# Moving key sums, a query projection and the carried total inside the decay stage of a hybrid attention block

## The chip, the cores and the metric

The kernel runs on the 8 cores of one Trainium2 chip. Each core runs the same program on its own 256 of the 2048 tokens, without talking to the others. The metric is the device time of one execution in microseconds (us), taken on the slowest core; lower is better.

## The reference

One layer of a streaming encoder with two mixers, joined by sigmoid gates. Branch A is gated linear attention in chunks of 64 tokens with a learned decay per channel; branch B is sliding-window attention with sinks. The part that the change touches is branch A:

```python
h = rmsnorm(x, g_pre[layer])
proj = jnp.einsum('btd,de->bte', h, w_in[layer])
(q_a, k_a, v_a, lr_a, z_a, q_b, k_b, v_b, z_b, m_a, m_b) = split_cols(proj)

decay_logit = jnp.einsum('btr,rk->btk', lr_a, w_decay_up[layer]) + b_decay_up[layer]
log_a = jax.nn.log_sigmoid(decay_logit.astype(jnp.float32)) / GLA_TAU
...
# per chunk of 64 tokens, inside gla_mixer
b = jnp.cumsum(g_, axis=1)
b_last = b[:, -1]
k_dec = k_ * jnp.exp(b_last[:, None] - b)
S = S * jnp.exp(b_last)[..., None] + jnp.einsum('bchk,bchv->bhkv', k_dec, v_)
o = jnp.einsum('bchk,bhkv->bchv', q_, S)
```

D_MODEL is 1024, the four heads of branch A have 128 key and 256 value channels. The state S that a core starts from depends on all tokens before its own.

## The kernel before

**What a core computes.** A core has two tiles of 128 tokens of its own (`NT` = 2), and fourteen tiles before them (`NPRE` = 14) that count only through the starting state of branch A. Activations and weights are kept in float32; each is split into a high and a low part, and a product is made of three matmuls, high by high, low by high and high by low (`three`). ScalarE (ACT) makes the high part, VectorE (DVE) or GpSimd (POOL) the low part (raw minus high). A projection of 1024 inputs to 512 outputs for both own tiles, a chunk, is 2 halves x 2 tiles x 12 matmuls of 128x128 by 128x512. The weights come in halves of 1 MB into a ring of four slots (`NRING`, `w_raw`, `w_hi`, `w_lo`); half n goes into slot n % 4 once half n - 4 was read.

**What sets the order.** A list, `PLAN`, names every job of TensorE (PE) with its PSUM banks. Every engine walks the same list, each issuing its own share of every job in that order; semaphores tie them together. `INSIDE` holds jobs that PE runs in the middle of a projection, after as many of its four steps as `INSIDE_AFTER` says. `HI_BEFORE` and `LO_BEFORE` say ahead of which job ACT and DVE split a half of the weights; by default that is the projection before.

**The decay stage** takes the middle of the program. It is a loop over 16 token tiles, s = 0 to 15, the own two first. Jobs of a step on PE:

- `K s` (function `keys`, with `lr s` inside it): keys of the tile (24 matmuls) and its low-rank decay input. It reads `pre_t_hi` and, for its last third, `pre_t_lo`.
- `sf s-1` (`decay_sums`): two matmuls that sum the decay logs of the tile before, from `la_hi` and `la_lo`. For the earlier tiles row 0 of the logs holds the total carried on from the nearer tiles, so the steps form a chain.
- `lg s` (`decay_logits`): one matmul from `lrk` and `wup` that gives the decay logits.
- `M q` (`key_sums`): 12 matmuls that add up decayed keys (`kd_hi`, `kd_lo`) times token rows (`row_hi`, `row_lo`) in four banks. q = 0 to 13 is the first half of the columns, 14 to 27 the second.

The chain behind `lg s` is: DVE adds the bias (L1396), takes the absolute value (L1399); ACT takes Exp and Ln (L1066, L1067); DVE makes the log `la` (L1403); ACT makes `la_hi` (L1071), then overwrites its row 0 with the carried total (L1079); DVE makes `la_lo` (L1406), then its row 0 (L1411). Only then may `sf s` start on PE. In between DVE turns the sums of the step before into decayed keys (`decay_keys`, L1247 and L1249) and carries the total on (`carry_on`, L1233). POOL makes `kd_lo`, `row_lo` and `pre_t_lo`, all on L1498.

Before the change `M q` runs in step q + 5 (q = s - 3 - `NT`), and behind the last step PE runs M 11, `sf 15`, M 12, M 14, M 13. The query projection of branch A (`qA`, one chunk) runs after all key sums, between the gate projection `zA` and the first half of the values, `vA 0`. Its results `q_own` are first read by `QA`, behind `vA 0`.

Of the kernel before, what the change touches and what calls it, by code (L numbers as in the profile page):

```python
# [15 lines left out]
P = 128  # L16
# [3 lines left out]
NT = TOK // P  # L20
NPRE = (SEQ - TOK) // P
# [31 lines left out]
def plan(*job, banks):  # L53
    PLAN.append((job, banks))
# [43 lines left out]
plan("M", NPRE - 3, banks=PASS[0])  # L98
plan("sf", NSTEP - 1, banks=(P1,))
plan("M", NPRE - 2, banks=PASS[0])  # L100

plan("M", NPRE, banks=PASS[1])
plan("M", NPRE - 1, banks=PASS[0])
for _q in range(NPRE + 1, 2 * NPRE):
    plan("M", _q, banks=PASS[1])

plan("zA", 0, banks=(M0, M1))
plan("qA", 0, banks=(M2, M3))
# [24 lines left out]
          ("yB", 1): [("lr", YB_STEP), ("K", YB_STEP), ("sf", YB_STEP - 1), ("lg", YB_STEP)],  # L133
          ("mA", 0): [("GO", 0), ("UP", 2), ("UP", 3)], ("mA", 1): [("OA", 0), ("OA", 1)],
# [4 lines left out]
INSIDE_AFTER = {("yB", 0): 1, ("out", 0): 1, ("zB", 0): NT + 1}  # L139
# [21 lines left out]
NRING = 4  # L161

# [20 lines left out]
for _job, _hi, _lo in (  # L183
        (("qB", 0), (None, None), (START, None)),
# [6 lines left out]

        (("zA", 0), (("M", NPRE + 2), ("M", NPRE + 5)), (("M", NPRE + 2), ("M", NPRE + 5))),
# [52 lines left out]
def build(nc, xt, xn, w, wd, wlr, pos, cols, rows, mats, out):  # L245
# [4 lines left out]
    with ExitStack() as ctx:  # L250
# [49 lines left out]
        ktw = b_mem.tile("ktw", [P, 2 * NT, P], f32)  # L300
        prob_at = pre_t_at + 8 * K1
# [16 lines left out]
        q_own = [a_mem.tile(f"q_own{t}", [P, QK], f32) for t in range(NT)]  # L318
# [92 lines left out]
        row_hi_ok, row_lo_ok, row_used = sem("row_hi_ok"), sem("row_lo_ok"), sem("row_used")  # L411
        t_hi_ok, mt_hi_ok = sem("t_hi_ok"), sem("mt_hi_ok")
# [90 lines left out]
        def piece(tiles, n, k):  # L503

            t = tiles[n % NRING]
# [7 lines left out]
        def _(sp):  # L513
# [3 lines left out]
            def load_half(n):  # L517
                if n >= NRING:
                    wait_half_read(sp, n - NRING)
                go(w_raw[n % NRING][:, :, :], w[n], w_in[n % NRING])  # L520

# [42 lines left out]
            for job, _ in PLAN:  # L564
# [12 lines left out]
                for n in used:  # L577
                    if n + NRING < len(HALVES):
                        load_half(n + NRING)
# [25 lines left out]
        def _(pe):  # L605
# [18 lines left out]
            def project_chunk(job, toks, state_banks=None, turn_kind=None):  # L624
# [5 lines left out]
                for step, (half, t) in enumerate(order):  # L630
                    n = chunk_halves(job)[half]
                    r = n % NRING
# [89 lines left out]
            def keys(job):  # L722
# [181 lines left out]
        def _(act):  # L904
# [10 lines left out]
            def split_half(n):  # L915

                if n:

                    act.wait_ge(w_in[n % NRING], 16 * (n // NRING + (1 if n % NRING else 0)))
                parts = split_parts(n)  # L920
                if parts:
                    for k, g in parts:
                        if n == 0 and k % (KT // 2) == 0:
                            act.wait_ge(first_in[2 * k // KT], 16)
                        ins = A(piece(w_hi, n, k), piece(w_raw, n, k), ACT.Copy, scale=g)  # L925
                        if n == 0:
# [36 lines left out]
            for job, banks in PLAN:  # L963
# [99 lines left out]
                elif kind == "lg":  # L1063
# [83 lines left out]
        def _(dve):  # L1147
# [10 lines left out]
            def split_half(n):  # L1158
# [107 lines left out]
            for job, banks in PLAN:  # L1266
# [115 lines left out]
                elif kind == "lg":  # L1382
# [240 lines left out]
```

## Time and profile before

| | |
|---|---|
| median of 2 runs | 497.85 us (496.89 to 498.81) |
| the profiled execution | 497.63 us |
| its span on the slowest core (core 7) | 495.9 us |
| spans of the eight cores | 489.3 to 495.9 us |
| PE busy on core 7 | 465.8 us, 94% of the span |
| DVE, ACT, POOL busy | 317.6, 271.5, 112.5 us |
| HBM traffic per core | 71.60 MB read, 147 GB/s |

The span runs from a core's first to its last instruction; 497.63 - 495.9 = 1.7 us of the time lie outside it. PE busy means that a matmul is in flight. The granted clock is the TensorE clock that the chip allows, as a share of the full 2.4 GHz; over the whole span it was 0.987 on core 7.

### The profile page before, as it was taken

The page shows a single profiled execution, that of the slowest core. Times are in us where ns is not written, and L with a number is a line of the kernel's source. Part 1 is how long each engine was busy: PE and PEld are TensorE (multiplying, and loading weights), DVE is VectorE, ACT ScalarE, POOL GpSimd, SP SyncE. Part 2 cuts the span into 40 slices and gives each one's busy share as a digit, 9 for nine tenths or more (in the row PEclk, how much of TensorE's full clock was granted, in tenths as well). Part 3 has the DMA queues.
Part 4 walks back from the last instruction along what each step waited for, and adds up shares of the span by engine and source line. Part 5 has one row for each costly group of instructions (what it writes and reads, how often), then busy time and mean ns, then how long its engine had stood idle before and what let it go on. Part 6 is the DMA issues. An engine that isn't in the chain of part 4 may idle for free. (4 is left out here: it accounts for less than half of the span.)

```text
span 495.9 us, 6823 instructions; the slowest of 8 cores (489.3 to 495.9 us)
## 1 busy us (share of the span) xinstructions
PE 465.8 (94%) x2548; PEld 384.5 (78%) x2548; DVE 317.6 (64%) x522; ACT 271.5 (55%) x500; POOL 112.5 (23%) x77
## 2 busy tenths in 40 slices
PE   1799799999999998999999979999999999999995
PEld 1787688777778886888888868888888887788884
DVE  5888858877755567776767670622652448796753
ACT  4674769977555445555555542824463355346451
POOL 0105301121012345544554434551000000000020
PEclk9999899999989999999999998999999999999998
DMA  7989845397801331222122151330553443329502
GB/s 191 326 270 286 308 179 203 97 318 259 305 1 42 126 130 66 92 81 82 65 82 89 44 213 39 110 105 2 196 186 109 146 167 118 140 86 309 217 26 86
DMA packets 17169, 73.10 MB, mean 147 GB/s; under 512 B 2160, under 2 KB 2416, under 8 KB 12016
## 3 DMA queue, kind: packets, MB, share of 16 engines
q1 hardware_dynamic: 17136, 72.66, 43.0%
q8 instruction: 21, 0.34, 0.3%
q14 instruction: 12, 0.10, 0.1%
HBM read 71.60 MB, written 1.05 MB: 147 GB/s over the span
## 5 line engine op out<-in xcount | busy, mean ns | idle before, releaser
L1167 DVE SCALAR_TENSOR_TENSOR w_lo<-w_raw,col_s,w_hi 128x512 fp32r<-128x512 f32 (+1 forms) x136 | 98.7, 789 | 32.4 <-ACT w_hi L925 32.1
L611 PE MATMUL bank<-w_hi,own_hi 128*128 128x512 f32 (+1 forms) x240 | 94.1, 392 | 3.2 <-DVE w_lo L1167 2.2
L925 ACT ACTIVATE w_hi<-w_raw,col_s 128x512 fp32r<-128x512 f32 (+1 forms) x136 | 85.0, 707 | 20.7 <-DMA w_raw<-in_w 20.7
L611 PE MATMUL bank<-w_lo,own_hi 128*128 128x512 f32 (+1 forms) x240 | 92.1, 384 | 0.0
L611 PE MATMUL bank<-w_hi,own_lo 128*128 128x512 f32 (+1 forms) x240 | 90.2, 385 | 0.0
L611 PEld LDWEIGHTS bank<-w_hi,own_hi 128*128 128x128 f32 x240 | 45.4, 189 | 13.6 <-DVE w_lo L1167 2.9
L611 PEld LDWEIGHTS bank<-w_lo,own_hi 128*128 128x128 f32 x240 | 45.4, 189 | 9.0
L611 PEld LDWEIGHTS bank<-w_hi,own_lo 128*128 128x128 f32 x240 | 45.3, 189 | 8.2
L1498 POOL TENSOR_TENSOR row_lo<-row_raw,row_hi 128x512 fp32r<-128x512 f32 x28 | 37.3, 1336 | 59.4 <-ACT row_hi L954 59.4
L611 PE MATMUL bank<-w_hi,pre_t_hi 128*128 128x512 f32 x112 | 45.6, 407 | 0.0
L1498 POOL TENSOR_TENSOR pre_t_lo<-pre_t_raw,pre_t_hi 128x1024 fp32r<-128x1024 f32 x14 | 34.0, 2428 | 48.6 <-ACT pre_t_hi L946 48.6
L611 PE MATMUL bank<-w_lo,pre_t_hi 128*128 128x512 f32 x112 | 44.6, 398 | 0.0
L611 PE MATMUL bank<-kd_hi,row_hi 128*128 128x512 f32 x112 | 44.4, 397 | 0.0
L611 PE MATMUL bank<-kd_hi,row_lo 128*128 128x512 f32 x112 | 44.4, 396 | 0.0
L611 PE MATMUL bank<-kd_lo,row_hi 128*128 128x512 f32 x112 | 44.1, 394 | 0.0
L1548 POOL TENSOR_TENSOR end_raw<-end_raw,gpost 128x512 f32<-128x512 f32 x2 | 2.6, 1286 | 142.2 <-ACT end_raw L1144 142.2
L954 ACT ACTIVATE row_hi<-row_raw 128x512 fp32r<-128x512 f32 x28 | 17.4, 624 | 22.5 <-DMA row_raw<-in_xn 22.5
L611 PE MATMUL bank<-w_hi,pre_t_lo 128*128 128x512 f32 x112 | 28.9, 400 | 0.0
L611 PEld LDWEIGHTS bank<-kd_lo,row_hi 128*128 128x128 f32 x112 | 21.4, 191 | 4.7
L611 PEld LDWEIGHTS bank<-w_hi,pre_t_hi 128*128 128x128 f32 x112 | 21.7, 193 | 4.3
L611 PEld LDWEIGHTS bank<-kd_hi,row_lo 128*128 128x128 f32 x112 | 21.5, 192 | 4.6
L611 PEld LDWEIGHTS bank<-w_lo,pre_t_hi 128*128 128x128 f32 x112 | 21.7, 193 | 4.3
(204 smaller groups left out, 863.5 us busy)
## 6 DMA issues: line engine op xcount, KB each, us to landing
w_raw<-in_w SPq DMA_DIRECT2D x40, 1024.0 KB, 6.1
pre_stat<-in_xn SPq DMA_DIRECT2D x14, 512.0 KB, 7.9
pre_t_raw<-in_xt SPq DMA_DIRECT2D x14, 512.0 KB, 3.3
row_raw<-in_xn SPq DMA_DIRECT2D x28, 256.0 KB, 2.6
x_stat<-in_xn SPq DMA_DIRECT2D x3, 512.0 KB, 20.6
w_raw<-in_w SPq DMA_DIRECT2D x2, 512.0 KB, 7.8
own_raw<-in_xt SPq DMA_DIRECT2D x2, 512.0 KB, 11.1
x_end<-in_xn SPq DMA_DIRECT2D x2, 512.0 KB, 7.9
```

What stands on the lines that cost most here:

```text
L611: return nc.tensor.matmul(dst, weights, moving, start=start, stop=stop)
L925: ins = A(piece(w_hi, n, k), piece(w_raw, n, k), ACT.Copy, scale=g)
L954: A(row_hi[q % NROW][:, :], row_raw[q % NROW][:, :], ACT.Copy).then_inc(row_hi_ok, 1)
L1167: ins = STT(piece(w_lo, n, k), piece(w_raw, n, k), g, as_f32(piece(w_hi, n, k)), ALU.mult, ALU.subtract)
L1498: return TT(dst, src, as_f32(high), ALU.subtract)
L1548: TT(e, e, gpost[:, half_cols(0)], ALU.mult).then_inc(norm_ok, 1)
```

## The change

It has three parts.

1. In the loop `M q` moves from step q + 5 to step q + 4, so step 4 has one as well, and M 11 is in step 15.
2. `qA` moves from behind `zA` to behind the last step. PE runs three of its four steps, then `sf 15`, then the fourth, and then M 12 to M 27 in plain order. Its weights are split inside the loop: ACT splits two of the four pieces of a half in each of M 1, M 2 (first half), M 4 and M 5 (second), DVE does its share in M 2, M 3, M 5 and M 6 (`IN_STEPS`, `split_pair`). So that these weights can be there, the ring's slots are dealt out anew behind `kA` (`SLOT`, `BEFORE_IN_SLOT`): `qA` goes where `yB 1` was, `zA` where the key weights were. `q_own` gets the space of a `soft`, `la_lo`, `la_hi` set.
3. Row 0 of the log: DVE copies it away (`first_row`), copies the total over it in the log's own tile, and then high and low part are made of the whole tile, with one instruction each.

```diff
-    if _s - 2 > NT:
-        plan("M", _s - 3 - NT, banks=PASS[0])
-plan("M", NPRE - 3, banks=PASS[0])
+    if _s >= NT + 2:
+        plan("M", _s - 2 - NT, banks=PASS[0])
 plan("sf", NSTEP - 1, banks=(P1,))
+plan("qA", 0, banks=(K0, D0))
 plan("M", NPRE - 2, banks=PASS[0])
-
-plan("M", NPRE, banks=PASS[1])
 plan("M", NPRE - 1, banks=PASS[0])
-for _q in range(NPRE + 1, 2 * NPRE):
+for _q in range(NPRE, 2 * NPRE):
...
 plan("zA", 0, banks=(M0, M1))
-plan("qA", 0, banks=(M2, M3))
...
+          ("qA", 0): [("sf", NSTEP - 1)],
...
+for _n in range(len(HALVES)):
+    if _n < KEPT + 4:
+        SLOT[_n], _prior = _n % NRING, _n - NRING
+    else:
+        SLOT[_n] = (_n + 2) % NRING
+        _prior = {KEPT + 4: KEPT + 2, KEPT + 5: KEPT + 3, KEPT + 6: KEPT, KEPT + 7: KEPT + 1}.get(_n, _n - NRING)
...
+    for _o in range(2):
+        IN_STEPS["hi", ("M", 1 + 3 * _part + _o)] = (_n, 2 * _o)
+        IN_STEPS["lo", ("M", 2 + 3 * _part + _o)] = (_n, 2 * _o)
...
+            def split_pair(n, k0):
+
+                act.wait_ge(w_in[SLOT[n]], 16 * (LOADS[n] - (0 if SLOT[n] else 1)))
+                for k, g in split_parts(n)[k0:k0 + 2]:
+                    ins = A(piece(w_hi, n, k), piece(w_raw, n, k), ACT.Copy, scale=g)
+                ins.then_inc(w_hi_ok if k0 else pair_hi_ok, 1)
...
-                    ins = A(la_hi[s % 3][:, :], la[s % 2][:, :], ACT.Copy)
-                    if s >= NT:
-
-                        link(ins)
-                        if s == NT:
-                            act.wait_ge(total_ok, 1)
-                        else:
-                            wait_taken(act, ("sf", s - 1), P1)
-                        ins = A(la_hi[s % 3][0:1, :], total[0:1, :], ACT.Copy)
-                    ins.then_inc(la_hi_ok, 1)
+                    A(la_hi[s % 3][:, :], la[s % 2][:, :], ACT.Copy).then_inc(la_hi_ok, 1)
...
+                for k, g in split_parts(n)[k0:k0 + 2]:
+                    ins = STT(piece(w_lo, n, k), piece(w_raw, n, k), g, as_f32(piece(w_hi, n, k)), ALU.mult,
+                              ALU.subtract)
...
-                    TT(total[0:1, :], bank[P1][0:1, :], la[s % 2][0:1, :], ALU.add).then_inc(empty[P1], 1)
+                    TT(total[0:1, :], bank[P1][0:1, :], first_row[0:1, :], ALU.add).then_inc(empty[P1], 1)
...
+                    ins = STT(a[:, :], a[:, :], 0.0, e[:, :], ALU.min, ALU.subtract)
+                    if s >= NT:
+                        link(ins)
+                        link(V.tensor_copy(first_row[0:1, :], a[0:1, :]))
+                        if s > NT:
+                            wait_taken(dve, ("sf", s - 1), P1)
+                        ins = V.tensor_copy(a[0:1, :], total[0:1, :])
+                    ins.then_inc(log_ok, 1)
...
-                    if s >= NT:
-                        if s > NT:
-                            wait_taken(dve, ("sf", s - 1), P1)
-                        link(ins)
-                        ins = TT(la_lo[s % 3][0:1, :], total[0:1, :], as_f32(la_hi[s % 3][0:1, :]), ALU.subtract)
-                    ins.then_inc(la_lo_ok, 1)
+                    TT(la_lo[s % 3][:, :], a[:, :], as_f32(la_hi[s % 3][:, :]), ALU.subtract).then_inc(la_lo_ok, 1)
```

**DVE inside a step.** First before the change, from L1403 of one step to L1396 of the next, then after it the same stretch in step 6 (M 2). The numbers behind names are buffers; `w_lo_53` is the first half of the query weights.

```order
L1403 SCALAR_TENSOR_TENSOR la_200<-la_200,soft_202 128x512
L1406 TENSOR_TENSOR la_lo_203<-la_200,la_hi_204 128x512
L1411 TENSOR_TENSOR la_lo_203<-total,la_hi_204 1x512
L1380 TENSOR_TENSOR lrk_214<-bank,lrk_214 32x128
L1396 SCALAR_TENSOR_TENSOR la_201<-bank,rs,b_decay 128x512
```

```order
L1439 SCALAR_TENSOR_TENSOR la_199<-la_199,soft_201 128x512
L1442 COPY first_row<-la_199 1x512
L1445 COPY la_199<-total 1x512
L1449 TENSOR_TENSOR la_lo_202<-la_199,la_hi_203 128x512
L1210 SCALAR_TENSOR_TENSOR w_lo_53<-w_raw_52,col_s,w_hi_54 128x512 x2
L1416 TENSOR_TENSOR lrk_215<-bank,lrk_215 32x128
L1432 SCALAR_TENSOR_TENSOR la_200<-bank,rs,b_decay 128x512
```

Two copies have come in ahead of `la_lo`, its row instruction has gone, and in M 2, M 3, M 5 and M 6 two pieces of a weight half stand between `la_lo` and `lrk`, on which `lg` of the next step waits.

**ACT inside a step.** The same place on ScalarE, before, and after in step 6.

```order
L1071 ACTIVATE la_hi_204<-la_200 128x512
L1079 ACTIVATE la_hi_204<-total 1x512
L954 ACTIVATE row_hi_84<-row_raw_76 128x512
L1053 ACTIVATE lrk_214<-bank 64x128
L946 ACTIVATE pre_t_hi<-pre_t_raw 128x1024
```

```order
L1102 ACTIVATE la_hi_203<-la_199 128x512
L985 ACTIVATE row_hi_85<-row_raw_77 128x512
L963 ACTIVATE w_hi_54<-w_raw_52,col_s 128x512 x2
L1084 ACTIVATE lrk_215<-bank 64x128
L977 ACTIVATE pre_t_hi<-pre_t_raw 128x1024
```

The row instruction has gone, and in M 1, M 2, M 4 and M 5 two pieces of weights stand ahead of `lrk` and `pre_t_hi`.

**PE around the last decay sums.** Before: end of M 11, `sf 15`, start of M 12. After: the third step of `qA`, `sf 15`, the start of the fourth.

```order
L611 MATMUL bank<-kd_hi_129,row_hi_87 128x512
L611 MATMUL bank<-kd_hi_129,row_lo_83 128x512
L611 MATMUL bank<-kd_lo_115,row_hi_87 128x512
L611 MATMUL bank<-la_hi_204,mat 128x512
L611 MATMUL bank<-la_lo_203,mat 128x512
L611 MATMUL bank<-kd_hi_130,row_hi_84 128x512
```

```order
L635 MATMUL bank<-w_hi_57,own_hi 128x512
L635 MATMUL bank<-w_hi_57,own_lo 128x512
L635 MATMUL bank<-w_lo_56,own_hi 128x512
L635 MATMUL bank<-la_hi_203,mat 128x512
L635 MATMUL bank<-la_lo_202,mat 128x512
L635 MATMUL bank<-w_hi_57,own_hi 128x512
```

PE issues as many instructions as before; one block of key sums and the projection have changed places.

## Rows read from the trace of the kernel before

**Rows 1.** The page, part 1: busy us, share of the span, instructions.

```profile
PE 465.8 (94%) x2548; PEld 384.5 (78%) x2548; DVE 317.6 (64%) x522; ACT 271.5 (55%) x500; POOL 112.5 (23%) x77
```

**Rows 2.** Waits of PE, core 7: us in total, times, longest.

```profile
PE bank L611 <- DVE w_lo L1167: 12.4, 3, 10.1
PE bank L611 <- DVE la_lo L1411: 4.5, 2, 2.9
```

**Rows 3.** Timeline, two waits of PE: start, us, instruction, idle before.

```profile
188.12 0.50 PE L611 MATMUL bank<-la_hi,mat 128*128 128x512 f32 x1 [1.64 <-DVE la_lo L1411]
...
297.62 0.50 PE L611 MATMUL bank<-la_hi,mat 128*128 128x512 f32 x1 [2.88 <-DVE la_lo L1411]
...
298.18 0.62 PE L611 MATMUL bank<-kd_hi,row_hi 128*128 128x512 f32 x1
...
301.59 0.40 PE L611 MATMUL bank<-kd_lo,row_hi 128*128 128x512 f32 x1
```

**Rows 4.** Windows around that wait: stretch, length, busy, granted clock.

```profile
297.60:301.60 4.00, 3.98 (x11) 3.13 (x12) 1.18 (x2) 2.67 (x4) 2.55 (x3) 0.57 0.00 0
```

**Rows 5.** Chain that ended last: start, us, what; 84 matmuls in a row.

```profile
471.29 19.07 PE bank L611 x84
```

**Rows 6.** Timeline of an undisturbed step, s = 13 to 14.

```profile
268.85 0.40 PE L611 MATMUL bank<-wup,lrk 96*128 96x512 f32 x1
...
272.58 1.40 DVE L1403 SCALAR_TENSOR_TENSOR la<-la,soft 128x512 f32<-128x512 f32 x1
...
274.01 0.64 ACT L1071 ACTIVATE la_hi<-la 128x512 fp32r<-128x512 f32 x1 [1.65 <-DVE la L1403]
...
274.68 0.63 ACT L1079 ACTIVATE la_hi<-total 1x512 fp32r<-1x512 f32 x1
...
275.22 0.62 ACT L954 ACTIVATE row_hi<-row_raw 128x512 fp32r<-128x512 f32 x1
275.34 0.69 DVE L1406 TENSOR_TENSOR la_lo<-la,la_hi 128x512 fp32r<-128x512 f32 x1 [1.36 <-ACT la_hi L1079]
...
275.91 1.29 POOL L1498 TENSOR_TENSOR row_lo<-row_raw,row_hi 128x512 fp32r<-128x512 f32 x1 [2.48 <-ACT row_hi L954]
...
276.14 1.60 DVE L1411 TENSOR_TENSOR la_lo<-total,la_hi 1x512 fp32r<-1x512 f32 x1
...
276.88 1.05 ACT L946 ACTIVATE pre_t_hi<-pre_t_raw 128x1024 fp32r<-128x1024 f32 x1
277.77 0.29 DVE L1380 TENSOR_TENSOR lrk<-bank,lrk 32x128 fp32r<-32x128 f32 x1
278.00 2.40 POOL L1498 TENSOR_TENSOR pre_t_lo<-pre_t_raw,pre_t_hi 128x1024 fp32r<-128x1024 f32 x1 [0.80 <-ACT pre_t_hi L946]
...
278.41 0.39 PE L611 MATMUL bank<-la_hi,mat 128*128 128x512 f32 x1
...
278.87 0.40 PE L611 MATMUL bank<-wup,lrk 96*128 96x512 f32 x1
```

**Rows 7.** Timeline, DVE's weight pieces beside POOL in the second pass of key sums.

```profile
316.89 1.34 POOL L1498 TENSOR_TENSOR row_lo<-row_raw,row_hi 128x512 fp32r<-128x512 f32 x1 [1.66 <-ACT row_hi L954]
316.99 1.78 DVE L1167 SCALAR_TENSOR_TENSOR w_lo<-w_raw,col_s,w_hi 128x512 fp32r<-128x512 f32 x1
318.19 1.74 POOL L1498 TENSOR_TENSOR row_lo<-row_raw,row_hi 128x512 fp32r<-128x512 f32 x1
```

**Rows 8.** Lines of DVE, 198 to 288 us: count, busy, mean ns of one.

```profile
L1249 DVE CAST kd_hi<-kd_f 128x512 fp32r<-128x512 f32 x9 | 3.8, 427 | 0.3
```

**Rows 9.** Timeline, the tail of the decay stage and the start of the late projections.

```profile
288.88 0.40 PE L611 MATMUL bank<-wup,lrk 96*128 96x512 f32 x1
...
300.34 1.28 POOL L1498 TENSOR_TENSOR kd_lo<-kd_f,kd_hi 128x512 fp32r<-128x512 f32 x1 [1.22 <-DVE kd_hi L1249]
...
346.63 5.39 DVE L1167 SCALAR_TENSOR_TENSOR w_lo<-w_raw,col_s,w_hi 128x512 fp32r<-128x512 f32 x8 [1.76 <-ACT w_hi L925]
...
354.43 0.69 ACT L1006 ACTIVATE th_a<-bank,half_rs 128x512 f32<-128x512 f32 x1 [2.03 <-PE bank L611]
```

More of the change, by code:

```diff
@@ L136 @@
 HELD = [job for jobs in INSIDE.values() for job in jobs]
-INSIDE_AFTER = {("yB", 0): 1, ("out", 0): 1, ("zB", 0): NT + 1}
+INSIDE_AFTER = {("yB", 0): 1, ("out", 0): 1, ("zB", 0): NT + 1, ("qA", 0): NT + 1}
 FILL = {}
@@ L161 @@
 NRING = 4
+KEPT = HALF_OF["kA"]
+SLOT, BEFORE_IN_SLOT, LOADS = {}, {}, {}
+for _n in range(len(HALVES)):
[4 more added lines that the diff above has]
+        _prior = {KEPT + 4: KEPT + 2, KEPT + 5: KEPT + 3, KEPT + 6: KEPT, KEPT + 7: KEPT + 1}.get(_n, _n - NRING)
+    BEFORE_IN_SLOT[_n] = _prior
+    LOADS[_n] = 1 if _prior < 0 else LOADS[_prior] + 1
+AFTER_IN_SLOT = {_a: _n for _n, _a in BEFORE_IN_SLOT.items() if _a >= 0}
 WITH_SIN, WITH_EXP_TANH, WITH_EXP_LN, WITH_SQRT = (
@@ L197 @@
         HI_BEFORE[_n], LO_BEFORE[_n] = _h or HI_BEFORE[_n], _l or LO_BEFORE[_n]
+IN_STEPS = {}
+for _part, _n in enumerate(chunk_halves(("qA", 0))):
+    del HI_BEFORE[_n], LO_BEFORE[_n]
+    for _o in range(2):
+        IN_STEPS["hi", ("M", 1 + 3 * _part + _o)] = (_n, 2 * _o)
+        IN_STEPS["lo", ("M", 2 + 3 * _part + _o)] = (_n, 2 * _o)
 STAT_JOBS = [("qB", 0), ("qB", 1), ("zB", 0), ("SC", 2), ("SC", 3), ("mB", 0), ("mB", 1), ("yB", 0)]
@@ L300, in build @@
         ktw = b_mem.tile("ktw", [P, 2 * NT, P], f32)
+        first_row = tile("first_row", [P, QK], f32, mt_at + 5 * K1 + 512)
         prob_at = pre_t_at + 8 * K1
@@ L317, in build @@
         oa = [a_mem.tile(f"oa{t}", [P, D], f32) for t in range(NT)]
-        q_own = [a_mem.tile(f"q_own{t}", [P, QK], f32) for t in range(NT)]
         qat = [a_mem.tile(f"qat{t}", [P, HEADS_A, P], f32) for t in range(NT)]
@@ L343, in build @@
             at = mem.take(2 * K1)
+            if n == 1:
+                q_own = [tile(f"q_own{t}", [P, QK], f32, at + 2 * K1 * t) for t in range(NT)]
             soft.append(tile(f"soft{n}", [P, QK], f32, at))
@@ L411, in build @@
         row_hi_ok, row_lo_ok, row_used = sem("row_hi_ok"), sem("row_lo_ok"), sem("row_used")
+        pair_hi_ok = sem("pair_hi_ok")
         t_hi_ok, mt_hi_ok = sem("t_hi_ok"), sem("mt_hi_ok")
@@ L503, in piece @@
         def piece(tiles, n, k):
-            t = tiles[n % NRING]
+            t = tiles[SLOT[n]]
             if HALVES[n][0] == "kv":
@@ L518, in load_half @@
                 if n >= NRING:
-                    wait_half_read(sp, n - NRING)
-                go(w_raw[n % NRING][:, :, :], w[n], w_in[n % NRING])
+                    wait_half_read(sp, BEFORE_IN_SLOT[n])
+                go(w_raw[SLOT[n]][:, :, :], w[n], w_in[SLOT[n]])
             def load_stat(n):
@@ L577, in _ @@
                 for n in used:
-                    if n + NRING < len(HALVES):
-                        load_half(n + NRING)
+                    if n in AFTER_IN_SLOT:
+                        load_half(AFTER_IN_SLOT[n])
                 if job == ("qB", 0):
@@ L631, in project_chunk @@
                     n = chunk_halves(job)[half]
-                    r = n % NRING
+                    r = SLOT[n]
                     if step == INSIDE_AFTER.get(job, NT):
@@ L730, in products @@
                 def products(part, w_part, kt):
-                    r = (n + kt // KH) % NRING
+                    r = SLOT[n + kt // KH]
                     return mm(dst[:, :], toks[part][:, kt, :], (w_hi, w_lo)[w_part][r][:, kt % KH, :],
@@ L930, in split_half @@
                 else:
-                    ins = A(flat(w_hi[n % NRING][:, :, :]), flat(w_raw[n % NRING][:, :, :]), ACT.Copy,
+                    ins = A(flat(w_hi[SLOT[n]][:, :, :]), flat(w_raw[SLOT[n]][:, :, :]), ACT.Copy,
                             scale=half_scale(n))
                 ins.then_inc(w_hi_ok, 1)
+            def split_pair(n, k0):
+                act.wait_ge(w_in[SLOT[n]], 16 * (LOADS[n] - (0 if SLOT[n] else 1)))
+                for k, g in split_parts(n)[k0:k0 + 2]:
+                    ins = A(piece(w_hi, n, k), piece(w_raw, n, k), ACT.Copy, scale=g)
+                ins.then_inc(w_hi_ok if k0 else pair_hi_ok, 1)
             def split_own(t):
@@ L1097, in _ @@
                         split_rows(n)
+                    if ("hi", job) in IN_STEPS:
+                        split_pair(*IN_STEPS["hi", job])
                     if q % NPRE == NPRE - 1:
@@ L1173, in split_half @@
                 else:
-                    r = n % NRING
+                    r = SLOT[n]
                     ins = STT(flat(w_lo[r][:, :, :]), flat(w_raw[r][:, :, :]), half_scale(n),
@@ L1177, in split_half, with split_pair @@
                 ins.then_inc(w_lo_ok, 1)
+            def split_pair(n, k0):
+                if k0:
+                    dve.wait_ge(w_hi_ok, n)
+                else:
+                    dve.wait_ge(pair_hi_ok, chunk_halves(("qA", 0)).index(n) + 1)
+                for k, g in split_parts(n)[k0:k0 + 2]:
+                    ins = STT(piece(w_lo, n, k), piece(w_raw, n, k), g, as_f32(piece(w_hi, n, k)), ALU.mult,
+                              ALU.subtract)
+                if k0:
+                    ins.then_inc(w_lo_ok, 1)
             def rstd(total, scale, dst):
@@ L1419, in _ @@
                     q = job[1]
+                    if ("lo", job) in IN_STEPS:
+                        split_pair(*IN_STEPS["lo", job])
                     if q % NPRE == NPRE - 1:
```

3 lines of the change are left out of this document (removed), and 1 row of the table START.

## The prediction

> **What bounds the kernel now.** I read the busy shares first: PE is busy 94% of the span [rows 1], and the change issues the same PE instructions, only in another order. So it can win no more than PE's idle time and what that idle time does to the clock. Next I read who PE waits for [rows 2]: 10.1 us of one wait is the start-up, which the change leaves alone; what it can reach is the wait for `la_lo`, 4.5 us in two pieces. The timeline places them [rows 3]. One, 1.64 us, is in step 4, the only one late in the loop without key sums behind `lg`. The other, 2.88 us, is ahead of `sf 15`, where only M 10 and M 11 stand between the last logits and their sums. Third, behind the second wait the clock is low: the window from 297.6 to 301.6 shows 0.57 granted [rows 4], a mix of 2.4 and 1.2 GHz. From 298.18 to 301.59 PE issues 8 matmuls, 0.426 us apart [rows 3]; at full clock they are 19.07 / 84 = 0.227 us apart [rows 5].
>
> Last, I read one ordinary step on all engines [rows 6]. PE repeats it every 278.87 - 268.85 = 10.02 us without a wait, but the other engines are close behind. `la_lo` is done at 276.14 + 1.60 = 277.74 and its sums go out at 278.41. `lrk` is done at 278.06 and its product goes out at 278.87. These reserves, 0.7 and 0.8 us, are what the added work of the change meets.
>
> **Part 1, key sums a step sooner.** Step 4 gets a block of 12 matmuls, 12 x 0.227 = 2.72 us, in front of the wait of 1.64 us. M 0 needs `kd_lo` and `row_lo` of steps that are over by then, so the wait goes: -1.64. The other steps keep their 10 us.
>
> **Part 2a, the query projection around `sf 15`.** Before, the chain from the product of `lg 15` at 288.88 to the sums at 297.62 takes 8.74 us [rows 3, 9]. After, M 11 (2.72) and three steps of `qA` (36 x 0.227 = 8.17) fill 10.9 us of PE, so the wait of 2.88 us goes, with 2.2 us to spare even if the chain is no shorter. With it goes the slow stretch: 8 x (0.426 - 0.227) = 1.59. M 13 needs the last `kd_lo`, done at 300.34 + 1.28 = 301.62 [rows 9], some 3.4 us behind the sums; 12 matmuls of `qA` and 12 of M 12, 5.4 us, lie between. Sum of 2a: -4.47.
>
> **Part 2b, what follows.** `qA` no longer separates `zA` from `vA 0`. The split that used to be `qA`'s at that place is done at 346.63 + 5.39 = 352.02, when PE is still at `zA` until 354.43 [rows 9]; `vA 0` takes over that place with the same count of pieces, so I cost it at 0. If this cover failed, PE would wait for part of 5.4 us. On SP's queue the loads behind `qA` stand ahead of the row load of M 12; the second waits for the end of `qA`, but the row load waits for the end of M 12, which is later. A row has three key sums, 8.2 us, to arrive and be split: 0.
>
> **Part 3, the total.** ACT loses 0.63 us a step. DVE loses L1411, which took 1.60 since it started while POOL ran: POOL's `row_lo` ended at 277.20, L1411 0.54 later [rows 6]. DVE gains two copies. No copy of one row in SBUF is in the trace. The nearest row is the cast of 128x512, 0.43 [rows 8]; L1079 shows that one row takes as long as 128 (0.63 against 0.64 [rows 6]). I take 0.43 each; the bounds are 0.29, the `lrk` row, and 0.69, the `la_lo` row. On the scale of [rows 6]: `la` ends at 273.98, the copies at 274.90, `la_hi` at 275.57, `la_lo` runs from 275.60 to 276.29. That is 1.45 us sooner than 277.74, though no PE wait hangs on it in ordinary steps: 0.
>
> The Trainium skill (VectorE: DVE Perf Modes, Mode 2x_2P) says that a float32 copy from SBUF to SBUF can move two elements a cycle by taking both read ports. Estimate from its 0.96 GHz: 0.27 us for 512 elements, and 0.42 with the fixed 150 cycles that the page's errata section measured, which agrees with the cast's 0.43. By 0.27 alone both copies would end 0.3 us sooner, which bears on the tie below.
>
> **Part 2c, the pieces of query weights inside the steps.** This is where the change can lose. In M 2, M 3, M 5 and M 6 DVE does two pieces, A and B, between `la_lo` and `lrk`. Alone a piece costs 5.39 / 8 = 0.67 [rows 9]; two of them and `lrk` (0.29) behind 276.29 would end at 277.9, in time for 278.87. But DVE and POOL do not run these instructions at once. The piece at 316.99 began 0.10 us behind a `row_lo` at 316.89 that ended at 318.23, and ended at 318.77, 0.54 later; the next POOL instruction, at 318.19, took 1.74 instead of 1.29 [rows 6, 7]. They take turns, one whole instruction each.
>
> Put into the step: `row_hi` starts 0.54 behind `la_hi`, at 275.47, ends at 276.09; `row_lo` runs from 276.16 to 277.45. A starts at 276.27, 0.1 too late, waits, and ends at 278.00. At 278.00 POOL also asks for its 2.40 us of `pre_t_lo` [rows 6]. If B is first, it ends at 278.67 and `lrk` at 278.96, a loss of 0.2. If POOL is first, B ends at 280.4 + 0.54 = 280.94, `lrk` at 281.25, and PE has lost about 2.4.
>
> Which of them comes first depends on the step before. In M 2 and M 5 ACT also has two pieces (at `la_hi`'s 0.63 each) ahead of `lrk` and `pre_t_hi`, which puts `pre_t_lo` some 0.5 us later. There B is first, and PE loses some tenths; I take 0.6 for M 2 and 0.3 for M 5. That late `pre_t_lo` then holds DVE's L1399 in the next step, so `la_lo` and A come 0.3 to 0.5 us later, while in M 3 and M 6 ACT has no pieces and POOL asks at its usual time. There POOL is first: 2 x 2.4 = 4.8. Sum of 2c: +5.7, bounds 0 (no long turn, the short losses inside the reserve) and 2 x 2.7 + 1.4 = 6.8. In M 1 and M 4, ACT pieces alone, `lrk` is late by 0.5 us of 0.8: 0.
>
> A rule of the Trainium skill speaks against this part: SBUF, State Buffer, section "SBUF: two separate sides", says that the port pair shared by VectorE and GpSimd is locked for a whole instruction and the loser blocks fully, for two SBUF inputs too. [rows 7] agrees: 1.78 us for a piece of 0.67. By the other reading, a shared bandwidth, the pieces would stretch a little and end before 278.9, and part 2c would cost nothing.
>
> **Sum.** -1.64 - 4.47 + 5.7 = -0.4. From the profiled execution (497.63, its span 495.9 and 1.7 outside) that gives 497.2, and the median of the runs, 497.85, is 0.2 above it, so both give the same forecast: 497.2 us, a gain and a loss of 6 us each that cancel.
>
> **Rivals.**
> - No long turns: 497.63 - 6.1 = 491.5. For it: undisturbed, A ends and POOL asks at the same 278.00, so 0.3 us (shorter copies) turns the order. Against: the disturbance from ACT goes the other way, and POOL won with 0.10 us in [rows 7].
> - One long turn, in M 3 only, as M 5 follows steps that have relaxed: 497.63 - 6.1 + 2.4 + 0.6 = 494.5.
> - Slower than before: the two long turns stop PE, and the clock falls behind each as it fell behind the 2.88 us wait. Price 1.59 each: 497.2 + 3.2 = 500.4. For it: the same slow stretch in [rows 3, 4]. Against: the stop would be 2.4, shorter than the 2.88 for which the trace shows it. It decides once a stop is as harmful as the one of 2.88 us.
> - The change doesn't do what it says: the wait for `sf 15` stays because ACT or DVE reach it late. PE has 10.9 us of work against 8.74, so I give it no chance of its own.
>
> **How the numbers follow.** Forecast 0.42, no long turns 0.25, one 0.15, slower with the clock 0.18. The likeliest case alone, by its bounds, is 496.0 to 498.3. The range takes in all cases: the lowest is 491.5 less 0.7 for the spread of runs, 490.8; the highest is 500.4, with 0.6 for the upper bound of 2c, 501.0. A change of 2%, 10 us, is about what a measurement of this kernel can tell from no change. No case reaches it: 487.9 would need more than all idle time named, 507.8 four such stalls with the clock. Faster 0.02, same 0.96, slower 0.02.
>
> **What would show it.** In the profile after: no PE wait of 1.64 in step 4 nor ahead of `sf 15`, and no slow stretch there; `la_lo` in one instruction of 0.69; PE waits for `lrk` of about 2.4 us in the steps behind M 3 and M 6, with a weight piece of some 2.9 us on DVE just before. The forecast is wrong if B comes ahead of `pre_t_lo` there, if the copies take much under 0.43, or if new waits open in the late projections.

## The result, and the profile after

The changed kernel takes 499.95 us, the median of 36 runs (the kernel before 497.92 us over 35 runs). The ratio is 1.0038, 95% interval 1.0027 to 1.0049: 2 us slower, less than the 2% that count as a change. The forecast was 497.2 us, slightly faster. Executions in which one die ran at a lower clock are in no ratio and in none of the experiments' times; of the experiment with key sums alone only one was undisturbed, so it has a time and no ratio.

The profiled execution took 501.0 us, its slowest core, core 1, 499.2. The page's busy shares answer to [rows 1]; PE works as long as before, DVE and ACT a little less.

```profile
PE 466.8 (93%) x2548; PEld 385.4 (77%) x2548; DVE 316.1 (63%) x536; ACT 261.7 (52%) x486; POOL 111.7 (22%) x77
```

PE's waits on core 1, over the whole span: us in total, times, longest. They answer to [rows 2].

```profile
PE bank L635 <- DVE w_lo L1191: 11.8, 3, 9.3
PE bank L635 <- DVE lrk L1416: 7.3, 4, 2.4
...
PE bank L635 <- DVE la_lo L1449: 0.5, 1, 0.5
```

The wait for `la_lo` has gone but for 0.5 us outside the loop. A wait for `lrk` has come. Between 150 and 320 us, the decay stage with all its key sums of the first pass, it is the only one, three times (the fourth, 1.5 us, stands ahead of that stretch):

```profile
PE bank L635 <- DVE lrk L1416: 5.8, 3, 2.4
```

The timeline gives the places, in answer to [rows 3]. The two sums for which PE waited before, `sf 4` behind step 4 at 189.13 and `sf 15` at 310.92, now start with no idle time in brackets. Between them stand the three new waits, ahead of the `lg` behind M 2, M 3 and M 6.

```profile
189.13 0.39 PE L635 MATMUL bank<-la_hi,mat 128*128 128x512 f32 x1
...
210.90 0.50 PE L635 MATMUL bank<-wup,lrk 96*128 96x512 f32 x1 [1.12 <-DVE lrk L1416]
...
223.53 0.50 PE L635 MATMUL bank<-wup,lrk 96*128 96x512 f32 x1 [2.35 <-DVE lrk L1416]
...
258.03 0.50 PE L635 MATMUL bank<-wup,lrk 96*128 96x512 f32 x1 [2.38 <-DVE lrk L1416]
...
310.92 0.39 PE L635 MATMUL bank<-la_hi,mat 128*128 128x512 f32 x1
```

What happens on the other engines in the step with M 3 is in the next rows, to be read beside [rows 6]. `row_lo` starts on POOL 0.04 us ahead of DVE's two weight pieces (L1210). POOL asks for `pre_t_lo` at 220.16 and has it in 2.45 us, so it hardly waited. The two pieces take 4.57 us instead of 1.4, `lrk` ends at 223.47, and PE has stood for 2.35 us.

```profile
216.42 0.41 DVE L1442 COPY first_row<-la 1x512 f32<-1x512 f32 x1
...
216.87 0.41 DVE L1445 COPY la<-total 1x512 f32<-1x512 f32 x1
...
217.98 0.69 DVE L1449 TENSOR_TENSOR la_lo<-la,la_hi 128x512 fp32r<-128x512 f32 x1 [0.70 <-ACT la_hi L1102]
...
218.55 1.29 POOL L1537 TENSOR_TENSOR row_lo<-row_raw,row_hi 128x512 fp32r<-128x512 f32 x1 [2.71 <-ACT row_hi L985]
218.59 4.57 DVE L1210 SCALAR_TENSOR_TENSOR w_lo<-w_raw,col_s,w_hi 128x512 fp32r<-128x512 f32 x2
...
220.16 2.45 POOL L1537 TENSOR_TENSOR pre_t_lo<-pre_t_raw,pre_t_hi 128x1024 fp32r<-128x1024 f32 x1 [0.32 <-ACT pre_t_hi L977]
...
223.19 0.28 DVE L1416 TENSOR_TENSOR lrk<-bank,lrk 32x128 fp32r<-32x128 f32 x1
```

The clock answers to [rows 4]. The two windows behind the long waits, then one in the undisturbed part of the loop; the granted clock is the third number from the end.

```profile
223.50:227.50 4.00, 3.97 (x11) 3.20 (x12) 3.36 (x6) 1.35 (x2) 0.75 (x1) 0.62 0.00 0
257.90:261.90 4.00, 3.87 (x10) 3.08 (x11) 3.33 (x7) 1.35 (x2) 0.65 (x1) 0.59 0.00 1
290.00:300.00 10.00, 10.00 (x56) 8.28 (x55) 6.43 (x10) 3.95 (x8) 3.89 (x3) 1.00 0.08 26
```

0.62 and 0.59 are mixes of 2.4 and 1.2 GHz. Behind each long wait stand up to 8 matmuls at 0.43 us from start to start instead of 0.23. All eight cores have both waits (2.35 to 2.38 us); counting stretches of five or more such matmuls, they follow 14 of the 16. (An expectation below says 13.)

**The account.** PE's waits in the decay stage were 1.64 + 2.88 = 4.52 us and are 1.12 + 2.35 + 2.38 = 5.85: +1.33. Slow matmuls, over all cores, were 42 and are 94; at 0.2 us each and shared by 8 cores, that is 1.05 us before and 2.35 after: +1.3. Together +2.6, with +1.3 to +2.4 measured by the interval.

### The profile page after: what moved, and what is told of

It is laid out like the page before. It is cut to its first block and busy times, and to the rows that moved or that the text cites. A ratio compares the mean times of both kernels' runs of the same rounds, so it can differ in the third digit from the quotient of the medians.

```text
span 499.2 us, 6809 instructions; the slowest of 8 cores (493.3 to 499.2 us)
## 1 busy us (share of the span) xinstructions
PE 466.8 (93%) x2548; PEld 385.4 (77%) x2548; DVE 316.1 (63%) x536; ACT 261.7 (52%) x486; POOL 111.7 (22%) x77
## 3 DMA queue, kind: packets, MB, share of 16 engines
HBM read 71.60 MB, written 1.05 MB: 146 GB/s over the span
## 5 line engine op out<-in xcount | busy, mean ns | idle before, releaser
L1191 DVE SCALAR_TENSOR_TENSOR w_lo<-w_raw,col_s,w_hi 128x512 fp32r<-128x512 f32 (+1 forms) x128 | 92.2, 783 | 31.5 <-ACT w_hi L949 31.4
L949 ACT ACTIVATE w_hi<-w_raw,col_s 128x512 fp32r<-128x512 f32 (+1 forms) x128 | 80.0, 704 | 16.2 <-DMA w_raw<-in_w 16.0
L635 PE MATMUL bank<-w_hi,pre_t_hi 128*128 128x512 f32 x112 | 44.6, 398 | 0.0
L1102 ACT ACTIVATE la_hi<-la 128x512 fp32r<-128x512 f32 x16 | 10.1, 633 | 36.3 <-DVE la L1445 34.8
L1097 ACT ACTIVATE soft<-soft 128x512 f32<-128x512 f32 x16 | 10.1, 633 | 32.6 <-DVE soft L1435 32.6
L1537 POOL TENSOR_TENSOR kd_lo<-kd_f,kd_hi 128x512 fp32r<-128x512 f32 x14 | 18.0, 1289 | 35.7 <-DVE kd_hi L1285 35.7
```

Of the source, the lines that this page charges most:

```text
L635: return nc.tensor.matmul(dst, weights, moving, start=start, stop=stop)
L1097: link(A(soft[s % 3][:, :], soft[s % 3][:, :], ACT.Exp, scale=-1.0))
L1102: A(la_hi[s % 3][:, :], la[s % 2][:, :], ACT.Copy).then_inc(la_hi_ok, 1)
L1191: ins = STT(piece(w_lo, n, k), piece(w_raw, n, k), g, as_f32(piece(w_hi, n, k)), ALU.mult, ALU.subtract)
L1537: return TT(dst, src, as_f32(high), ALU.subtract)
```

## The experiments

All changes are in `kernel`; line numbers are each kernel's own. Where two experiments are compared, both ratios are to the kernel before.

### Part 3 alone, and part 1 alone

The first experiment is the kernel before with the hunks of part 3 and nothing else:

```diff
+                        link(V.tensor_copy(first_row[0:1, :], a[0:1, :]))
+                        if s > NT:
+                            wait_taken(dve, ("sf", s - 1), P1)
+                        ins = V.tensor_copy(a[0:1, :], total[0:1, :])
...
-                        ins = A(la_hi[s % 3][0:1, :], total[0:1, :], ACT.Copy)
```

> The kernel before with part 3 alone: the total is copied into the log's own tile by DVE. My theory: la_lo is ready 1.45 us sooner in every step, which ordinary steps don't need, but the two waits of before do: 1.64 becomes about 0.2 and 2.88 about 1.4, and the slow stretch of the clock behind the second (1.6) may go. That is 2.9 to 4.5 us less than before, ratio 0.991 to 0.994. Rival: DVE's two copies a step fill up its queue, lrk comes later and PE waits there; then the time is that of before or more.

Measured: 494.46 us, ratio 0.9914 (0.9884 to 0.9944). The wait in step 4 is gone, and the one ahead of `sf 15` is 1.44 or 1.45 us on all cores. The timeline of its core 7, and the window behind that wait:

```profile
294.56 0.50 PE L612 MATMUL bank<-la_hi,mat 128*128 128x512 f32 x1 [1.45 <-DVE la_lo L1405]
```

```profile
294.60:298.60 4.00, 3.43 (x14) 2.51 (x14) 0.03 (x1) 1.16 (x3) 1.53 (x2) 1.00 0.54 193
```

The clock stays at 1.00 behind 1.45 us, where it fell behind 2.88. So part 3 by itself is worth 4 us, out of 1.64 + 1.43 of wait and the slow stretch. The second experiment is the kernel before with part 1:

```diff
-    if _s - 2 > NT:
-        plan("M", _s - 3 - NT, banks=PASS[0])
-plan("M", NPRE - 3, banks=PASS[0])
+    if _s >= NT + 2:
+        plan("M", _s - 2 - NT, banks=PASS[0])
```

> The kernel before with part 1 alone: key sums one step sooner. My theory: the wait of 1.64 in step 4 goes, but the block of key sums (2.72) that covered the last chain is gone too, so the wait ahead of the last sums grows from 2.88 to about 5.6, with a slow stretch at least as long: 1 to 2 us slower than before. Rival: the last wait is set by something other than the chain from the last logits, and part 1 alone gains 1.6 us.

Measured: 499.36 us in one execution. The wait in step 4 is gone, and ahead of `sf 15` PE waits about the sum of the old wait and the 12 matmuls of M 11 that have left the place, 2.88 + 2.72 = 5.60:

```profile
PE bank L610 <- DVE la_lo L1410: 5.6, 1, 5.6
```

A slow stretch stands behind it on all eight cores. Part 1 needs part 2's projection in the place that it empties.

### POOL held back: do the long turns cost what the sum says?

The changed kernel, with `pre_t_lo` kept behind DVE's pieces in M 3 and M 6:

```diff
+                    if job in (("K", 8), ("K", 11)):
+                        pool.wait_ge(w_lo_ok, chunk_halves(("qA", 0))[job[1] == 11])
                     pool.wait_ge(pre_hi_ok, i + 1)
```

> The changed kernel, with one wait added on POOL in steps 8 and 11: pre_t_lo starts only when DVE has done both weight pieces. Theory of turns: the two waits of PE for lrk of 2.35 us shrink to about 0.5 each and the slow clock behind them goes, 6 us less than the changed kernel and 4 less than before. Rival (ACT's own pieces make lrk late, or the pieces are simply too much work for DVE): the waits stay at 2.3, and the time is that of the changed kernel, 2 us over before.

Measured: ratio 0.9925 (0.9891 to 0.996), against 1.0038 for the changed kernel, 5.6 us apart. The long waits are gone; what is left, on its core 2, are four short ones, 1.10 and 0.91 us behind M 2 and M 5, and 0.23 behind M 3 and M 6:

```profile
PE bank L635 <- DVE lrk L1416: 2.5, 4, 1.1
```

No slow stretch is left. Less wait by 5.85 - 2.5 = 3.3 us, and 2.35 us of slow clock gone, make 5.7. The two long turns and the clock behind them are the whole loss, and more.

### Part 3 undone in the changed kernel

```diff
+                    if s >= NT:
...
+                        ins = A(la_hi[s % 3][0:1, :], total[0:1, :], ACT.Copy)
...
-                        link(V.tensor_copy(first_row[0:1, :], a[0:1, :]))
...
+                        ins = TT(la_lo[s % 3][0:1, :], total[0:1, :], as_f32(la_hi[s % 3][0:1, :]), ALU.subtract)
```

> The changed kernel with part 3 undone. My prediction took part 3 as worth nothing. Theory of turns: la_lo is done 1.45 us later, so A ends later against POOL in every step with pieces: waits of 2.4 to 3.2 in all four, some 10 us instead of 5.8, and 4 to 8 us more than the changed kernel with the clock. Rival (part 3 is off every path): the time of the changed kernel.

Measured: 494.94 us, ratio 0.9934 (0.9912 to 0.9955). It was to be slower; it is 5 us faster than the changed kernel. PE's waits, on its core 6, are 0.89 behind M 2 and M 5 and 0.66 behind M 3 and M 6:

```profile
PE bank L635 <- DVE lrk L1425: 3.1, 4, 0.9
```

My theory of the order of DVE and POOL fell here. DVE and POOL in M 2 and in M 3 of that kernel:

```profile
206.88 1.61 DVE L1456 TENSOR_TENSOR la_lo<-total,la_hi 1x512 fp32r<-1x512 f32 x1
208.42 1.40 DVE L1219 SCALAR_TENSOR_TENSOR w_lo<-w_raw,col_s,w_hi 128x512 fp32r<-128x512 f32 x2
```

```profile
206.65 1.30 POOL L1545 TENSOR_TENSOR row_lo<-row_raw,row_hi 128x512 fp32r<-128x512 f32 x1 [2.47 <-ACT row_hi L985]
208.98 3.09 POOL L1545 TENSOR_TENSOR pre_t_lo<-pre_t_raw,pre_t_hi 128x1024 fp32r<-128x1024 f32 x1 [1.04 <-ACT pre_t_hi L977]
...
219.44 3.56 POOL L1545 TENSOR_TENSOR pre_t_lo<-pre_t_raw,pre_t_hi 128x1024 fp32r<-128x1024 f32 x1 [0.56 <-ACT pre_t_hi L977]
```

POOL asks at 208.98, before the second piece has begun, and again at 219.44, 0.08 us into the first piece at 219.36. Both times DVE's two pieces go through undisturbed (1.40 us), and POOL waits: 3.09 and 3.56 us for work of 2.40. It is so in all four steps of all eight cores. Turns, one instruction each, would have put POOL between the pieces.

### Who comes first?

Two kernels ask what decides. In the first, the changed kernel with the total's copy, piece A of M 3 and M 6 is held back by a wait until `row_lo` is done, so that it isn't itself blocked when POOL asks:

```diff
+                        if q in (3, 6):
+                            before = [j for j, _ in PLAN[:PLAN.index((job, banks)) + 1]]
+                            dve.wait_ge(row_lo_ok, sum(len(row_split(j)) for j in before if j[0] in ("lg", "M")
+                                                       and not (j[0] == "lg" and j[1] < 2)))
                         split_pair(*IN_STEPS["lo", job])
```

> The changed kernel, but in M 3 and M 6 DVE waits for POOL's row_lo before it starts piece A, instead of starting 0.04 us behind it and being held. A then starts some 0.1 us behind the end of row_lo, and POOL asks for pre_t_lo some 0.2 to 0.3 us into A, about as before. Theory 1 (the long turn comes from how the two meet when A itself was held: POOL gets in only behind a held piece, as in the kernel without the total's copy, where it lost to B when A was not held): B comes first, pre_t_lo takes about 3.5 us instead of 2.45, lrk ends some 1.5 us sooner, PE's waits in M 3 and M 6 shrink from 2.35 to 0.4 to 0.9 us, no slow stretch stands behind them, and the kernel is 5 to 7 us faster than the changed one: ratio to before 0.990 to 0.995. Theory 2 (whoever asked first comes next once A is done): POOL asks while A runs and B is issued later, so POOL is first again, PE's waits stay at 2.2 to 2.6 us with slow stretches behind them, and the ratio is 1.002 to 1.006.

Measured: ratio 1.0075 (1.0048 to 1.0102), waits of 2.57 to 2.61 us on every core, slow stretches behind 14 of 16. Theory 1 falls, POOL is first again (its core 6):

```profile
219.51 3.52 DVE L1210 SCALAR_TENSOR_TENSOR w_lo<-w_raw,col_s,w_hi 128x512 fp32r<-128x512 f32 x2 [1.20 <-POOL row_lo L1541]
```

```profile
219.78 2.70 POOL L1541 TENSOR_TENSOR pre_t_lo<-pre_t_raw,pre_t_hi 128x1024 fp32r<-128x1024 f32 x1 [0.30 <-ACT pre_t_hi L977]
```

This wait had put a break of 1.20 us in front of piece A. In the kernel without the total's copy DVE had none: the row instruction L1456 and both pieces follow on each other. The second kernel puts a break into that one, and nothing else:

```diff
                     if ("lo", job) in IN_STEPS:
+                        dve.wait_ge(la_lo_ok, q + NT + 3)
                         split_pair(*IN_STEPS["lo", job])
```

> The changed kernel with part 3 undone, where B always came ahead of pre_t_lo although POOL had asked, and where DVE now waits for the end of its own row instruction (la_lo L1456) before it issues piece A in M 2, M 3, M 5 and M 6. A so starts some 0.1 us later and not on the heels of a held instruction. Theory 1 (POOL loses to a DVE instruction when DVE has run without a break since it was itself held by POOL): with the break POOL is next behind A in M 2 and M 5, where it asks 0.4 to 0.5 us into A; pre_t_lo takes 2.4 to 2.6 us there instead of 3.09, B some 2.9 us instead of 0.73, and PE waits 2.5 to 3.2 us ahead of lg 7 and lg 10, with slow stretches. In M 3 and M 6 POOL asks before A starts and takes its turn ahead of A; PE waits about 2.3 to 2.6. The time goes to about that of the kernel before or above, 497 to 502. Theory 2 (the break does not matter, something else in the order of the instructions decides): B stays first in M 2 and M 5, the waits there stay at 0.9 to 1.1 us, and the time stays within 4 us of the version without the break, some 495 to 499.

Measured: 500.46 us in one run. DVE and POOL in M 2 of its core 6, to be laid beside the rows above:

```profile
205.94 1.62 DVE L1456 TENSOR_TENSOR la_lo<-total,la_hi 1x512 fp32r<-1x512 f32 x1
207.59 3.50 DVE L1219 SCALAR_TENSOR_TENSOR w_lo<-w_raw,col_s,w_hi 128x512 fp32r<-128x512 f32 x2
```

```profile
208.04 2.50 POOL L1546 TENSOR_TENSOR pre_t_lo<-pre_t_raw,pre_t_hi 128x1024 fp32r<-128x1024 f32 x1 [1.03 <-ACT pre_t_hi L977]
```

L1456 ends at 207.56 and the first piece starts at 207.59, where without the wait it started 0.07 before that end. By this 0.1 us POOL is first: `pre_t_lo` takes 2.50, the pieces 3.50, and PE waits 3.10 behind M 2 and 2.86 behind M 5, on all eight cores, with a slow stretch each time. Theory 1 forecast this for M 2 and M 5: the break matters. In M 3 and M 6 it missed: no long wait came there; POOL asks for `pre_t_lo` in M 3 only at 222.28, after both pieces, which I put down to the long wait in the step before.

A simpler rival is that the break only changed how early POOL asks, from 0.17 to 0.30 us before the recorded end of the first piece. The traces speak against it. In the twelve traces, all cores, between 195 and 345 us, POOL asked 403 times at least 0.07 us before the recorded end of a piece that had another right behind it and was served next (242 of these with 0.20 us or less); 32 times it was not, and these 32 are the four steps of the kernel with part 3 undone and no added wait, with 0.15 to 0.18 us in M 2 and M 5 and 0.64 to 0.67 in M 3 and M 6. So a held row instruction with both pieces on its heels is the exception, and in M 2 and M 5 the added wait ends it.

What stays open is why. Theory 1's own reason does not carry over: in the changed kernel piece A is itself held, B follows without a break, and POOL gets in between. The pieces of the second pass follow each other without a break too, and POOL gets in between them: there, in the kernel before, a `row_lo` asks 0.10 us before the port is free and has to wait just so long (1.39 for 1.29).

```profile
322.60 1.39 POOL L1498 TENSOR_TENSOR row_lo<-row_raw,row_hi 128x512 fp32r<-128x512 f32 x1 [0.97 <-ACT row_hi L954]
```

### At which wait does the clock fall?

The kernel with spread pieces (next part) has no wait over 0.4 us in the loop. Idle copies on ACT ahead of three `lrk` give it three:

```diff
+                    for _ in range({11: 4, 13: 5, 15: 6}.get(s, 0)):
+                        link(A(junk[:, 0:QK], b_decay[:, :], ACT.Copy))
```

> The kernel with DVE's pieces spread, in which PE has no wait over 0.4 us in the loop, with idle copies on ACT (0.68 us each with their link) ahead of the lrk of steps 11, 13 and 15: 4, 5 and 6 of them. They put three waits on PE ahead of lg 11, lg 13 and lg 15, of some 1.9, 2.6 and 3.3 us (reserve of 0.8 us taken off). It asks at which length the clock falls. Theory: the length of the wait is what counts. Then the slow stretch, 7 or 8 matmuls at 0.43 us instead of 0.23, stands behind the wait of 3.3 on all eight cores, behind 2.6 on nearly all, and behind 1.9 on some or none, as 1.64 left the clock alone on all cores of the kernel before and 2.35 brought it down on 13 of 16 here. Rival: the place counts (the steps behind M 3 and M 6 have something else that the clock answers to, as the second turn of POOL); then these waits, with neither weight pieces nor a held DVE beside them, show no regular slow stretch up to 2.6. The copies leave all results as they are; time about 8 us over the kernel with spread pieces, some 500.

Measured: 497.97 us. The waits were shorter than planned, by 0.3 us at the first place, 0.9 at the second and 1.0 at the third: a copy takes 0.65 us instead of 0.68, and the reserve at those places, 1.0 to 1.6 us, is larger than the 0.8 I took off. So nothing was learned at 2.6 and 3.3 us here. Timeline of its core 6, and the windows behind the last and the second wait:

```profile
250.37 0.50 PE L635 MATMUL bank<-wup,lrk 96*128 96x512 f32 x1 [1.63 <-DVE lrk L1417]
...
272.37 0.50 PE L635 MATMUL bank<-wup,lrk 96*128 96x512 f32 x1 [1.71 <-DVE lrk L1417]
...
295.01 0.56 PE L635 MATMUL bank<-wup,lrk 96*128 96x512 f32 x1 [2.33 <-DVE lrk L1417]
```

```profile
295.00:299.00 4.00, 3.99 (x11) 3.16 (x12) 3.32 (x6) 2.04 (x4) 0.71 (x1) 0.57 0.97 387
272.20:276.20 4.00, 3.83 (x22) 3.22 (x23) 3.37 (x4) 1.99 (x4) 2.40 (x1) 1.00 0.12 50
```

On four of the eight cores a wait of 2.3 us brings the clock down without any weight piece beside it, so the pieces and POOL's turn are not needed for the fall. Whether they make it likelier is not settled: nearly the same wait, 2.35 us, had 14 of 16 in the changed kernel. All waits in the decay stage together, from the eight traces of each kernel:

| wait of PE, us | kernel | slow stretch behind it |
|---|---|---|
| 0.9 to 1.1 | POOL held back; after, M 2 | none |
| 1.45 | part 3 alone | 0 of 8 |
| 1.6 | before, step 4; idle copies | 0 of 16 |
| 1.7 | idle copies | 1 of 8 |
| 2.3 | idle copies | 4 of 8 |
| 2.35 | after, M 3 and M 6 | 14 of 16 |
| 2.6 | piece behind row | 14 of 16 |
| 2.9 | before, `sf 15`; break ahead of pieces | 14 of 16 |
| 3.1 | break ahead of pieces | 8 of 8 |
| 5.6 | part 1 alone | 8 of 8 |

Ahead of the decay stage PE waits for POOL's `q_rope` (L1523 of the kernel before), for 2.6 us on 48 cores of the twelve traces together; the granted clock falls behind 33 of these waits. So the length of a wait alone doesn't say whether the clock falls.

### Pieces spread over the step

DVE does piece A while it would wait for `la_hi`, and piece B behind `lrk`:

```diff
                     ins.then_inc(log_ok, 1)
+                    due = IN_STEPS.get(("lo", ("M", s - 2 - NT)))
+                    if due:
+                        split_piece(*due)
                     dve.wait_ge(la_hi_ok, s + 1)
...
+                    due = IN_STEPS.get(("lo", ("M", s - 3 - NT)))
+                    if due:
+                        split_piece(due[0], due[1] + 1)
...
-                    if ("lo", job) in IN_STEPS:
-                        split_pair(*IN_STEPS["lo", job])
```

> The changed kernel with DVE's two weight pieces placed apart: the first while DVE waits for la_hi, the second behind lrk. ACT's pieces stay. Theory of turns: no wait of PE for lrk above 0.5 us, none of 2.35, no slow stretch behind them; 5 to 6 us less than before, ratio 0.988 to 0.990. Rival (ACT's pieces or the sheer work are the cause): waits of about 2 us stay, time like the changed kernel.

Measured: 492.51 us, ratio 0.9871 (0.9839 to 0.9902). One wait is left on its core 1:

```profile
PE bank L635 <- DVE lrk L1415: 0.2, 1, 0.2
```

With part 3 undone in that kernel:

> The kernel of e4_pieces_spread with part 3 undone. If part 3 is off every path, the time of e4_pieces_spread. If the first piece ahead of la_lo uses up what part 3 had gained: PE waits ahead of the decay sums, 0.2 to 1.0 us in each of the steps 5 to 11, some 3.4 us in all.

Measured: 494.49 us, ratio 0.9938 (0.9914 to 0.9963). PE now waits for `la_lo`, four times, 2.5 us in all. By the two ratios the total's copy is worth some 3 us with the pieces out of the way:

```profile
PE bank L635 <- DVE la_lo L1461: 2.5, 4, 0.8
```

Last, ACT's two pieces are set apart as well, one behind `row_hi` and one behind `pre_t_hi`:

```diff
+                    if ("hi", ("M", s - 3 - NT)) in IN_STEPS:
+                        split_second(*IN_STEPS["hi", ("M", s - 3 - NT)])
```

> The kernel of e4_pieces_spread with ACT's pieces apart as well: one behind row_hi, one behind pre_t_hi. If ACT's pair still delays lrk or POOL, this is up to 0.7 us under e4_pieces_spread; if spreading DVE's was enough, the same within 0.3 us: ratio to before 0.986 to 0.988.

Measured: 490.97 us, ratio 0.9847 (0.9824 to 0.987), with no PE wait at all from 150 to 320 us. By the ratios it beats the kernel before by 7.6 us and the changed one by 9.5; against DVE's pieces alone the intervals overlap.

## Why the prediction missed

**The sign was wrong, and one step decided it.** The forecast had -0.4 us and the measurement has +2.0. The step that failed is the price of the two long turns in part 2c: they were put down at 2.4 us each and the clock behind them at nothing. The rival "slower than before", which adds the clock, had 500.4 us and a chance of 0.18. It happened. Its stated point of decision was whether a stop of 2.4 us harms as much as one of 2.88; the table answers that 2.35 brings the clock down nearly every time.

The trace of before had the answer in it, and the prediction did not read it. In the decay stage it has two lengths, 1.64 with no fall and 2.88 with a fall on 6 of 8 cores. But ahead of the decay stage PE waits for `q_rope`, 2.40 to 2.61 us on six cores, and behind it the clock fell on four of the six (0, 3, 6 and 7). On core 7, with the window behind it:

```profile
58.16 0.66 PE L688 MATMUL bank<-mat_raw,q_rope 128*128 128x128 f32 x4 [2.61 <-POOL q_rope L1523]
```

```profile
58.20:62.20 4.00, 4.00 (x20) 3.71 (x21) 3.08 (x5) 2.76 (x5) 0.00 (x0) 0.63 0.49 205
```

An estimate by these rows is 2 x 4/6 x 1.59 = 2.1 us for the clock, and 499.3 us in place of 497.2.

Term by term, forecast against measured: part 1 -1.64 and -1.64, the wait at `sf 15` -2.88 and -2.88, its slow stretch -1.59 and -1.05, the waits of part 2c +5.7 and +5.85, the clock behind them 0 and +2.35. Of the 3.0 us between the two sums the clock is 2.35.

**Part 1 and part 2a.** Both waits went, and the slow stretch at `sf 15` with them. The gain was sized from core 7, which had a stretch of 8 slow matmuls; the mean over cores is 1.05 us, not 1.59.

**Part 2b.** No new wait in the late projections.

**Part 2c.** M 3 and M 6 were off by none (2.35 and 2.38 against 2.4). M 2 was off by 0.5 (1.12 against 0.6), and the rows give a reason that the prediction put at nothing: ACT's pieces in M 1 make `pre_t_lo` late, and it holds DVE's L1435 (0.69 us when nothing holds it) in the step of M 2.

```profile
199.87 2.40 POOL L1537 TENSOR_TENSOR pre_t_lo<-pre_t_raw,pre_t_hi 128x1024 fp32r<-128x1024 f32 x1 [1.04 <-ACT pre_t_hi L977]
...
200.82 2.01 DVE L1435 SCALAR_TENSOR_TENSOR soft<-la 128x512 f32<-128x512 f32 x1
```

On core 1 piece A so starts 8.48 us behind its `lg` in M 2 and 7.33 in M 5. M 5 (0.3 forecast, none measured) was spared by the long wait of M 3: with POOL held back in M 3 it starts at 8.26 and PE waits 0.91 there. That the errors of M 2 and M 5 nearly cancel is luck. The chain that led to the long turns held: A is late by 0.04 us, is blocked for the whole `row_lo`, and POOL's `pre_t_lo` comes ahead of B. The rule under it, that the two take turns one instruction each, is too simple, as the kernel with part 3 undone shows. The Trainium skill (SBUF, State Buffer, section "SBUF: two separate sides") has the pair of ports locked for a whole instruction; two pieces that take 4.57 us instead of 1.4 agree with it.

**Part 3.** The copies take 0.41 us against 0.43, and `la_lo` one instruction of 0.69, as foreseen. The value of 0 was wrong twice. By itself the part saves 4 us; I judged it beside part 1 and 2a only, which take the same waits away. In the full change it costs 5 us: with the row instruction on ACT and DVE the pieces pass POOL unhindered, and without it they meet POOL in the bad order. The sum had this cost inside 2c without knowing that part 3 was its cause.

**The size of the rest.** The terms measured in the profiles give +2.6 us for +2.0; the 0.6 between them is not explained.

## What to carry to other kernels

When a forecast puts a new stop on TensorE, price the clock behind it by the nearest stops anywhere in the trace, on all cores and not on the one that the page shows. A part that shortens a chain can cost more than it saves if it moves two engines that share a port into each other's way; undo each part in the full change as well as trying it alone. Work that fits into an engine's idle time should be put into it piece by piece, not as a block ahead of an instruction that others wait for: that alone turned +2 us into -7.6.

## What the hardware showed that I had not expected

- A wait that put a break of 0.1 us into DVE's row of instructions turned the order of DVE and POOL on all eight cores and made a wait of PE of 0.89 us into 3.10. Elsewhere POOL, when it had asked 0.07 us or more before the recorded end of a piece, came next in 403 cases of 403.
- The clock's fall is not a step. It came behind 1.7 us of waiting on 1 core of 8, behind 2.3 on 4 of 8 in one kernel and behind 2.35 in 14 cases of 16 in another, behind 2.6 in 14 of 16 at one place and 33 of 48 at another, behind 2.9 in 14 of 16 and behind 3.1 and 5.6 on all, and it costs 1 to 1.6 us when it comes (5 to 8 matmuls, 0.2 us each); behind waits of 2.6 us and more it sometimes lasted for 9 to 13 of them.
